# Router logits in four 32-column strips, and a new order for the output projection and the last norm, in a hybrid decoder step on Trainium2

## The chip, the core and the metric

The kernel runs on one core of a Trainium2 chip. The metric is the device time of one launch in microseconds, the median of three runs. The kernel's engines each run their own queue of instructions in order and wait for each other by semaphores: TensorE (matrix products, called PE in the profile, its weight loads PEld), VectorE (DVE), ScalarE (ACT), GpSimd (POOL) and SyncE (SP, which issues most transfers).

## The reference

One layer of a decoder over 544 tokens: a prompt of 512 rows and 8 sampled sequences of 4 rows (32 rows together), 1024 columns. The stretch that the change touches is the end of the mixing part and the router of the mixture of experts:

```python
merged = jax.nn.sigmoid(bg_lru) * out_a + jax.nn.sigmoid(bg_conf) * out_b
x = x + gt1 * (merged @ w_out)
hf = rmsnorm(x, g_ffn) * (1.0 + sc2) + sh2
x = x + gt2 * moe(hf, w_router, b_router, w_gate, w_up, w_down)
...
logits = hf.astype(jnp.float32) @ w_router.astype(jnp.float32) + b_router.astype(jnp.float32)
probs = jax.nn.softmax(logits, axis=-1)
```

There are 16 experts in 4 groups; a token goes to the two best experts of the best group. The router is a 1024 x 16 product in float32.

## The kernel before, in words

The 544 tokens are five row tiles: four of 128 prompt rows and one of 32 sample rows. `TURN = [4, 0, 1, 2, 3]` is the order in which they pass the output projection, so "tile 0" below is the samples and "tile 4" the last prompt rows. The program is written out by hand per engine; there is no scheduler, and the order of each engine's work is the order of its code.

The work loop (line 1378) ends with the eight merged chunks; VectorE multiplies the last one and adds it (lines 1953 and 1955). Then w_out follows. The samples are one product in four 32-row strips (line 1448). Each prompt tile has two halves of 512 columns: a plain float32 half (`w_out_plain`, line 1458) and a split half (`w_out_split`, line 1470), in which merged and w_out are each cut into a high and a low part and three products are summed. ScalarE makes the high parts (`merged_high`, line 1138, and line 1158 for the weights), VectorE the low parts (lines 2021 and 2028).

Per tile there follow: the residual in two halves on VectorE (lines 2057 and 2061), the sum of squares on ScalarE (line 1146), mean, root and a Newton step (lines 2072, 1152 and 1704 to 1707), the norm in two passes (lines 2081 and 2084), the turn of the normed rows on TensorE (`hf_turn`, line 1481), the copies of the turned rows out of PSUM by VectorE (line 2092) and ScalarE (line 1130), half each, and the logits (line 1491): eight products in which the turned rows are the held operand and the router's 16 columns the moving one. In between lie the first weight units of the experts: ScalarE makes a unit's high part (`unit_high`, line 1121), VectorE its low part (`unit_low`, line 2039), and a raw buffer is free for the next load when the low part is done (line 681). `keep_busy` (line 1498) issues products of ones whose result nobody reads.

When all logits are there, VectorE adds the bias (lines 2126 to 2130) and works out the routing (to line 2192); then GpSimd gathers the rows of the first expert.

Some semaphores that the order below names: `out_ps` counts finished halves of w_out, `x1_ok` finished rows of the residual, `hf_sum` normed tiles, `hft_tr` turned tiles, `hft_dve` and `hft_act` their copies, `lg_ps` finished logits.

Of the kernel before, what the change touches and what calls it, by code (L numbers as in the profile page):

```python
# [9 lines left out]
ALU = mybir.AluOpType  # L10
ACT = mybir.ActivationFunctionType
# [14 lines left out]
GC = 4  # L26
# [34 lines left out]
def build(nc, a):  # L61
# [8 lines left out]
    with ExitStack() as ctx:  # L70
# [105 lines left out]
        last_h = carve(region_d, 4352, (D,))  # L176

# [56 lines left out]
        wr = sb("wr", [P, KC, NE])  # L234
        br = sb("br", [P, NE])
# [68 lines left out]
        wt_ps = sem("wt_ps")  # L304
# [25 lines left out]
        samp_ok = sem("samp_ok")  # L330
        conv_ok = sem("conv_ok")
# [43 lines left out]
        rank_ps = sem("rank_ps")  # L375
# [349 lines left out]
        def _(pool):  # L725
# [129 lines left out]
            add_block(KC - 1)  # L855
            pool.wait_ge(w_lo_ok, 18)
# [5 lines left out]
            for i, t in enumerate(TURN):  # L862
                n = TILES[t]
                pool.wait_ge(hf_sum, i + 1)
                g.dma_start(hf_scr[t * P:t * P + n, :], hf[0:n, i % 2, :]).then_inc(hf_store[i % 2], 16)
# [69 lines left out]
        def _(act):  # L935
# [186 lines left out]

            def hft_half(i):

                n = TILES[TURN[i]]
                act.wait_ge(hft_tr, i + 1)
                if i >= 2:

                    act.wait_ge(lg_ps, i - 1)
                s_.activation(hft[:, i % 2, 4:KC, 0:n],  # L1130
                              ps[:, 5, :].rearrange("p (k c) -> p k c", k=4)[:, :, 0:n], ACT.Copy).then_inc(hft_act, 1)
# [15 lines left out]

            def root(i):
# [11 lines left out]
            square_rows(0)  # L1160
            square_rows(1)
            merged_high(2)
            root(0)
            root(1)
            for i in range(2, NT):
                if i == NT - 1:
                    hft_half(2)
                square_rows(i)
                if i < NT - 1:
                    merged_high(i + 1)  # L1170
                else:
                    hft_half(i - 1)
                root(i)
                if i < NT - 1:
                    hft_half(i - 2)
                if i >= 3:
                    unit_high(i - 3)
            s_.activation(spt[:, 1, 0:1], eps_ln[:, :], ACT.Exp)
            hft_half(NT - 1)
# [102 lines left out]
        def _(pe):  # L1282
# [154 lines left out]
            drained(pe, len(work) - 1)  # L1437
            drained(pe, len(work) - 2)
            pe.wait_ge(merged_ok, KC)


            def w_out_samples():

                for h in range(2):
                    pe.wait_ge(wo_full[h], 16)
# [6 lines left out]
            def w_out_plain(i):  # L1452
# [7 lines left out]
                ins.then_inc(out_ps, 1)  # L1460

            def w_out_split(i):
# [4 lines left out]
                for k in range(KC):  # L1467
# [4 lines left out]
                ins.then_inc(out_ps, 1)  # L1472

            def hf_turn(i):
# [5 lines left out]
                for k in range(KC):  # L1480
# [936 lines left out]
```

## Time and profile before

| | us |
|---|---|
| median of three runs | 891.76 |
| the three runs | 886.55, 891.76, 893.41 |
| the profiled execution, its own time | 891.43 |
| its span, first to last instruction | 889.5 |
| TensorE busy | 839.6 (94%) |
| VectorE busy | 680.3 (76%) |
| ScalarE busy | 457.6 (51%) |
| GpSimd busy | 290.1 (33%) |

The mean granted clock of TensorE is 0.992 of 2.4 GHz. The share of busy time is an average over the whole span; the change concerns the stretch from 464 to 540 us. There the chain of waits is the view to read: it goes back from the last instruction of the span, step by step, to what each one waited for. The time between two starts on an engine says more of TensorE than the length of one product, since products overlap.

### The profile page before, as it was taken

Reading aid. Unit: us, or ns where it says so; the run is one execution under the profiler, and the core shown is the slowest. Engines: PE = TensorE matmul, PEld = TensorE weight load, DVE = VectorE, ACT = ScalarE, POOL = GpSimd, SP = SyncE. Lnnn points to the kernel's source line nnn. Section 1 sums busy time; section 2 is a strip of 40 time slices with the busy share of each in tenths; the row PEclk is TensorE's granted clock in tenths of the full one; section 3 lists DMA queues with packets and bytes.
Section 4 is the critical chain, followed back from the end, with each engine's and each line's share of the span. In section 5 each row is a group of like instructions: output and inputs, shape, how many; then the busy total and the mean of one; then the engine's idle time right before and its main releaser. Section 6 shows DMA issues by size and latency. Waiting matters only on the chain.

```text
span 889.5 us, 13732 instructions
## 1 busy us (share of the span) xinstructions
PE 839.6 (94%) x5633; PEld 723.2 (81%) x5633; DVE 680.3 (76%) x962; ACT 457.6 (51%) x422; POOL 290.1 (33%) x220
## 2 busy tenths in 40 slices
PE   2899999999999999999999997899999999999996
PEld 2798888999997999899995666688887877777773
DVE  2438999999978988642026767789989989898866
ACT  5352322233259566821212142477776877777855
POOL 4346758777820000023310002023232345421105
PEclk9999999999999999999999999899999999999999
DMA  9987776632121212132446134789999999999962
GB/s 314 340 274 236 244 263 222 227 99 85 58 96 48 95 48 96 48 114 93 172 171 257 54 118 146 269 293 351 374 363 335 376 360 350 358 364 362 349 211 101
DMA packets 76396, 194.23 MB, mean 218 GB/s; under 512 B 7879, under 2 KB 48967, under 8 KB 65949
## 3 DMA queue, kind: packets, MB, share of 16 engines
q1 hardware_dynamic: 71245, 182.19, 57.4%
q0 software_dynamic: 4944, 10.78, 4.5%
q8 instruction: 45, 0.74, 0.3%
q10 hardware_dynamic: 144, 0.38, 0.1%
q14 instruction: 18, 0.15, 0.0%
HBM read 185.41 MB, written 15.95 MB: 226 GB/s over the span
## 4 chain that ended last, share of the span: by engine, by line
PE 57%; DVE 18%; DMA 14%; ACT 6%; issue 2%; SPq 2%; POOL 1%; DVEq 0%; ACTq 0%
PE ps L1378 40%; DMA ring_a<-in_w_up 9%; DVE slot_c L2039 8%; ACT slot_c L1121 3%; DMA ring_a<-in_w_gate 3%; PE ps L1470 3%; DVE slot_a L2039 3%; PE ps L1458 2%; PE ps L1576 2%; PE ps L1288 2%; SPq L558 2%; DMA region_b<-in_w_ada 1%; DVE region_b L2179 1%; PE ps L1407 1%; PE ps L1338 1%
## 5 line engine op out<-in xcount | busy, mean ns | idle before, releaser
L778 POOL TENSOR_TENSOR w_lo<-ring_a,w_hi 128x2048 fp32r<-128x2048 f32 x23 | 106.4, 4625 | 249.2 <-ACT w_hi L969 249.1
L2039 DVE TENSOR_TENSOR slot_c<-ring_a,slot_c 128x2048 fp32r<-128x2048 f32 x72 | 163.9, 2288 | 20.2 <-ACT slot_c L1121 19.9
L1121 ACT ACTIVATE slot_c<-ring_a 128x2048 fp32r<-128x2048 f32 x72 | 137.3, 1916 | 43.6 <-DMA ring_a<-in_w_gate 27.3
L1378 PE MATMUL ps<-hm_hi,w_hi 128*128 128x272 f32 x720 | 150.4, 290 | 0.0
L1806 DVE SCALAR_TENSOR_TENSOR ps<-region_b,rt,ps 128x512 f32<-128x512 f32 x224 | 148.2, 750 | 0.0
L1378 PE MATMUL ps<-hm_hi,w_lo 128*128 128x272 f32 x720 | 148.1, 288 | 0.0
L1378 PE MATMUL ps<-hm_lo,w_hi 128*128 128x272 f32 x720 | 147.8, 287 | 0.0
L1576 PE MATMUL ps<-slot_c,xgt_hi 128*128 128x512 f32 x384 | 126.7, 400 | 1.8 <-DVE slot_c L2039 1.6
L1378 PEld LDWEIGHTS ps<-hm_hi,w_hi 128*128 128x128 f32 x720 | 111.8, 188 | 14.2 <-issue 13.4
L1378 PEld LDWEIGHTS ps<-hm_lo,w_hi 128*128 128x128 f32 x720 | 112.5, 188 | 0.0
L1378 PEld LDWEIGHTS ps<-hm_hi,w_lo 128*128 128x128 f32 x720 | 112.1, 188 | 0.0
L1576 PEld LDWEIGHTS ps<-slot_c,xgt_hi 128*128 128x128 f32 x384 | 72.3, 188 | 22.3 <-DVE slot_c L2039 5.2
L878 POOL DMA_INDIRECT acc_scr<-region_d,idx_i x14 | 28.0, 2003 | 180.5 <-ACT region_d L1201 180.5
L969 ACT ACTIVATE w_hi<-ring_a 128x2048 fp32r<-128x2048 f32 x32 | 61.1, 1910 | 42.8 <-PE ps L1378 29.1
L1576 PE MATMUL ps<-slot_c,xgt_lo 128*128 128x512 f32 x192 | 76.1, 396 | 0.0
L2039 DVE TENSOR_TENSOR slot_a<-ring_a,slot_a 128x2048 fp32r<-128x2048 f32 x24 | 54.9, 2288 | 12.5 <-ACT slot_a L1121 12.4
L1121 ACT ACTIVATE slot_a<-ring_a 128x2048 fp32r<-128x2048 f32 x24 | 46.0, 1916 | 28.2 <-PE ps L1576 12.4
L1378 PE MATMUL ps<-z_lo,w_hi 128*128 128x272 f32 x256 | 53.5, 290 | 1.0 <-DVE z_hi L1931 0.9
L1595 PE MATMUL ps<-slot_c,act_hi 128*128 128x512 f32 x176 | 51.4, 400 | 1.7 <-DVE slot_c L2039 1.7
L1378 PE MATMUL ps<-z_hi,w_hi 128*128 128x272 f32 x256 | 53.0, 288 | 0.0
L870 POOL DMA_INDIRECT region_d<-hf_scr,idx_i x11 | 38.2, 3477 | 34.8 <-DVE idx_i L2192 32.4
L1576 PE MATMUL ps<-slot_a,xgt_hi 128*128 128x512 f32 x128 | 46.0, 422 | 2.5 <-issue 2.5
(357 smaller groups left out, 1497.5 us busy)
## 6 DMA issues: line engine op xcount, KB each, us to landing
ring_a<-in_w_gate SPq DMA_DIRECT2D x32, 1024.0 KB, 7.8
ring_a<-in_w_up SPq DMA_DIRECT2D x32, 1024.0 KB, 8.3
ring_a<-in_w_down SPq DMA_DIRECT2D x32, 1024.0 KB, 7.1
ring_a<-in_w_in SPq DMA_DIRECT2D x24, 1024.0 KB, 7.0
region_c<-in_w_ada SPq DMA_DIRECT2D x20, 1024.0 KB, 5.7
ring_a<-in_w_conf_o SPq DMA_DIRECT2D x4, 1024.0 KB, 5.1
ring_a<-in_w_lru_o SPq DMA_DIRECT2D x4, 1024.0 KB, 5.1
region_d<-in_w_ada SPq DMA_DIRECT2D x3, 1024.0 KB, 13.1
```

The costliest lines, as they stand in the source:

```text
L558: sp.dma_start(ada_w[b][h], a["w_ada"][0].rearrange("(k p) n -> p k n", p=P) [:, :, h * D + 2 * b * P:h * D + 2 * (b + 1) * P]).then_inc(a ...
L778: g.tensor_tensor(w_lo[:, q % 2], raw[split_at[q] % 2], w_hi[:, q % 2].bitcast(F32), ALU.subtract)\
L870: g.indirect_dma_start(out=xg[s], out_offset=None, in_=hf_scr, in_offset=bass.IndirectOffsetOnAxis(ap=idx_i[:, e:e + 1], axis=0), bounds_c ...
L878: g.indirect_dma_start(out=acc_scr, out_offset=bass.IndirectOffsetOnAxis(ap=idx_i[:, e:e + 1], axis=0), in_=yb[0:CAP, s, :], in_offset=Non ...
L969: s_.activation(w_hi[:, q % 2], raw[n % 2], ACT.Copy).then_inc(w_hi_ok, 1)
L1121: s_.activation(hi_slot(n), raw_slot(n), ACT.Copy).then_inc(unit_hi, 1)
L1378: ins = mm(ps[:, bank(n) + h, 0:HALF], w[:, q % 2, k, m * P:(m + 1) * P], x[:, k, h * HALF:(h + 1) * HALF], start=(k == 0 and w is w_hi an ...
L1470: ins = mm(ps[:, (2 * i - 1) % 4, :], x[:, k, :], w[:, k, :], start=(k == 0 and x is mg_hi and w is wo_hi), stop=(k == KC - 1 and w is wo_lo))
L1576: ins = mm(ps[:, b, :], x[:, 4 * c + k, :], w[:, k, :], start=(c == 0 and k == 0 and x is xgt_hi and w is w_h), stop=(c == 1 and k == 3 an ...
L1595: ins = mm(ps[:, first + h, :], x[:, 2 * c + k, :], w[:, k, h * DE:(h + 1) * DE], start=(c == 0 and k == 0 and x is hi and w is w_h), stop ...
L1806: ch.do(v.scalar_tensor_tensor(dc[:, k, 0:TP] if j == 30 else sums[j % 2], glu[:, k, j:j + TP], rt[:, k, R_CW + j:R_CW + j + 1], sums[j % ...
L2039: v.tensor_tensor(lo_slot(n), raw_slot(n), hi_slot(n).bitcast(F32), ALU.subtract).then_inc(unit_lo, 1)
```

## The change

The logits of a tile are no longer eight products that hold the turned rows. The router's weights are copied into a tile of 32 columns per chunk (`sct`, used long before for the modulation), and the turned rows move: chunk k writes into 32 rows of PSUM, strip k mod 4, so that four strips each get the sum of two chunks. ScalarE copies the four strips out of PSUM, and one product with a 0/1 matrix (`strip_sum`) adds the four strips and turns them back to rows. GpSimd makes the copies and the 0/1 matrix early, in front of one of its splits.

Around it the order changes. The plain half of tile 1 begins ahead of the samples with three of its eight chunks. The split half of tile 4 is cut in two, with sum 1 and strips 2 between. ScalarE makes the high part of the next merged tile ahead of the squares. The last tile's norm is done in halves: the square of each half when its residual is there, the multiplication by the gain ahead of the root, then one pass per half, and the turn of the first half begins ahead of the second half's pass. The copy of the first half of turned tile 3 goes from VectorE to ScalarE. Around the last two tiles 28 products of ones (20 and 8) leave, and 24 come at one place. The semaphores `rank_ps` and `wt_ps` are folded into `idx_ps`.

```diff
+            pool.wait_ge(bd_in, 16 * 6)
+            pool.wait_ge(ada_k, ada_done + 2 * KC)
+            ch.link(g.tensor_copy(sct[:, :, 0:NE], wr[:, :, :]))
+            ch.link(g.tensor_tensor(strip_sum, ident[:, 0:NE], ident[:, CT:CT + NE], ALU.add))
+            ch.link(g.tensor_tensor(strip_sum, strip_sum, ident[:, 2 * CT:2 * CT + NE], ALU.add))
+            g.tensor_tensor(strip_sum, strip_sum, ident[:, 3 * CT:3 * CT + NE], ALU.add).then_inc(wr_ok, 1)
...
+            def strips_copy(i):
+                n = TILES[TURN[i]]
+                act.wait_ge(lgs_ps, i + 1)
+                if i >= 2:
+                    act.wait_ge(lg_ps, i - 1)
+                s_.activation(lgt[i % 2][:, 0:n], ps[:, 7, 256:256 + n], ACT.Copy).then_inc(lgs_sb, 1)
...
+            def square_last_rows(h):
+                t = TURN[NT - 1]
+                act.wait_ge(x1_ok, NT + 1 - h)
+                act.wait_ge(ssq_ok, 2 * NT - h)
+                hs = slice(h * 512, (h + 1) * 512)
+                s_.activation(yb[:, 1, hs], x1[:, t, hs], ACT.Square, accum_out=spt[:, 3, 0:1] if h else ssq[:, t:t + 1])\
+                  .then_inc(ssq_ok, 1)
...
-            def logits(i):
+            def logit_strips(i):
+                n = TILES[TURN[i]]
+                pe.wait_ge(hft_dve, i + 1)
+                for k in range(KC):
+                    if k == GC:
+                        pe.wait_ge(hft_act, i + 1)
+                    j = k % 4
+                    ins = mm(ps[CT * j:CT * (j + 1), 7, 256:256 + n], sct[:, k, :], hft[:, i % 2, k, 0:n],
+                             start=(k < 4), stop=(k >= 4))
+                ins.then_inc(lgs_ps, 1)
+
+            def logit_sum(i):
                 t = TURN[i]
                 n = TILES[t]
-                pe.wait_ge(hft_act, i + 1)
-                pe.wait_ge(hft_dve, i + 1)
-                for k in range(KC):
-                    ins = mm(ps[0:n, 6, t * NE:(t + 1) * NE], hft[:, i % 2, k, 0:n], wr[:, k, :],
-                             start=(k == 0), stop=(k == KC - 1))
-                ins.then_inc(lg_ps, 1)
+                pe.wait_ge(lgs_sb, i + 1)
+                mm(ps[0:n, 6, t * NE:(t + 1) * NE], lgt[i % 2][:, 0:n], strip_sum, start=True, stop=True)\
+                  .then_inc(lg_ps, 1)
...
+            w_out_plain(1, 0, 3)
             w_out_samples()
-            for i in (1, 2):
-                w_out_plain(i)
-                w_out_split(i)
+            w_out_plain(1, 3, KC)
+            w_out_split(1)
+            w_out_plain(2)
+            w_out_split(2)
             pe.wait_ge(last_sb, 3)
             w_out_plain(3)
             hf_turn(0)
             w_out_split(3)
-            logits(0)
+            pe.wait_ge(wr_ok, 1)
+            logit_strips(0)
             hf_turn(1)
             w_out_plain(4)
-            logits(1)
+            logit_sum(0)
+            logit_strips(1)
             hf_turn(2)
-            w_out_split(4)
-            logits(2)
+            w_out_split(4, 0, GC)
+            logit_sum(1)
+            logit_strips(2)
+            w_out_split(4, GC, KC)
             hf_turn(3)
-
-            logits(3)
+            logit_sum(2)
             pe.wait_ge(x1_half, 6)
-            keep_busy(1, 20)
+            keep_busy(1, 24)
+            logit_strips(3)
             hf_turn(4)
-            keep_busy(1, 8)
-            logits(4)
+            logit_sum(3)
+            logit_strips(4)
+            logit_sum(4)
             keep_busy(1, 56)
...
+            def hf_norm_last():
+                t = TURN[NT - 1]
+                dve.wait_ge(ssq_ok, 2 * NT + 1)
+                ch.wait()
+                v.scalar_tensor_tensor(ssq[:, t:t + 1], ssq[:, t:t + 1], 1.0 / D, spt[:, 3, 0:1], ALU.mult, ALU.add)\
+                 .then_inc(rms_ask, 1)
+                dve.wait_ge(rms_sqrt, NT + 1)
+                ch.link(newton(P, t, t + 1))
+                for h in range(2):
+                    hs = slice(h * 512, (h + 1) * 512)
+                    ins = v.scalar_tensor_tensor(hf[:, 0, hs], hf[:, 0, hs], rstd[:, t:t + 1], sh2_bc[:, 0, hs],
+                                                 ALU.mult, ALU.add).then_inc(hf_sum, 1)
```

The order of three engines, where the prediction rests on it. In the rows, `ring_a` is the plain half's weights and `region_c` the merged rows, `slot_c` the split weights, `region_d` the normed and turned rows, `region_b` the residual rows, `ps` PSUM.

TensorE at the opening of w_out, before:

```order
1809 L1378 MATMUL ps<-z_lo,w_hi 128x272 x2
1810 L1378 MATMUL ps<-z_hi,w_lo 128x272 x2
1811 L1448 MATMUL ps<-region_c 32x256 [waits wo_full0,merged_ok,wo_full1,pair_dve]
1812 L1448 MATMUL ps<-region_c 32x256
1813 L1448 MATMUL ps<-ring_a,region_c 32x256 x2
```

and after the change:

```order
1809 L1421 MATMUL ps<-z_lo,w_hi 128x272 x2
1810 L1421 MATMUL ps<-z_hi,w_lo 128x272 x2
1811 L1500 MATMUL ps<-ring_a,region_c 128x512 [waits wo_full1,pair_dve]
1812 L1500 MATMUL ps<-ring_a,region_c 128x512 x2
1813 L1490 MATMUL ps<-region_c 32x256 [waits merged_ok,wo_full0]
```

Three of tile 1's plain products (two passes each) now stand ahead of the samples, and only the samples wait for the last merge (`merged_ok`).

ScalarE from the second root to the last tile, before:

```order
192 L1146 ACTIVATE region_d,ssq<-region_b 128x1024 [waits ssq_ok,x1_ok]
193 L1138 ACTIVATE mg_hi<-region_c 128x1024 [waits out_ps,merged_ok]
194 L1152 ACTIVATE nt<-ssq 128x1 [waits rms_ask]
...
202 L1146 ACTIVATE region_d,ssq<-region_b 128x1024 [waits ssq_ok,x1_ok]
203 L1130 ACTIVATE region_d<-ps 128x512 [waits lg_ps,hft_tr]
204 L1152 ACTIVATE nt<-ssq 128x1 [waits rms_ask]
205 L1121 ACTIVATE slot_c<-ring_a 128x2048 [waits out_ps,unit_full3]
206 L1178 ACT_TABLE_LOAD
207 L1178 ACTIVATE spt<-eps_ln 128x1
208 L1130 ACTIVATE region_d<-ps 128x512 [waits lg_ps,hft_tr]
```

and after the change:

```order
192 L1164 ACTIVATE mg_hi<-region_c 128x1024 [waits out_ps,merged_ok]
193 L1172 ACTIVATE region_d,ssq<-region_b 128x1024 [waits ssq_ok,x1_ok]
194 L1187 ACTIVATE nt<-ssq 128x1 [waits rms_ask]
...
206 L1147 ACTIVATE region_d<-ps 128x512 [waits lgs_ps,hft_tr]
207 L1180 ACTIVATE region_d,ssq<-region_b 128x512 [waits ssq_ok,x1_ok]
208 L1187 ACTIVATE nt<-ssq 128x1 [waits rms_ask]
209 L1137 ACTIVATE region_d<-ps 128x512 [waits lgs_ps,hft_tr]
210 L1130 ACTIVATE slot_c<-ring_a 128x2048 [waits out_ps,unit_full3]
211 L1157 ACTIVATE region_d<-ps 128x128 [waits lg_ps,lgs_ps]
212 L1147 ACTIVATE region_d<-ps 128x512 [waits lgs_ps,hft_tr]
213 L1157 ACTIVATE region_d<-ps 128x128 [waits lg_ps,lgs_ps]
214 L1222 ACT_TABLE_LOAD
```

The high part of merged tile 3 (`mg_hi`) stands ahead of the square; at the end the last square is of 512 columns and stands behind a copy of turned tile 3, and the load of the Exp table stands behind the last strips' copy.

VectorE, the last tile, before:

```order
341 L2057 TENSOR_TENSOR region_d<-ps,region_b 128x512 [waits out_ps]
342 L2061 TENSOR_TENSOR region_b<-region_b,region_d 128x512 [waits x1_half]
343 L2092 COPY region_d<-ps 128x512 [waits lg_ps,hft_tr,x1_ok]
344 L2072 TENSOR_SCALAR ssq<-ssq 128x1 [waits ssq_ok]
...
348 L1707 SCALAR_TENSOR_TENSOR rstd<-nt,rstd 128x1 [waits dve_step]
349 L2081 SCALAR_TENSOR_TENSOR region_d<-region_b,rstd 128x1024 [waits hft_tr,hf_store0,dve_step]
350 L2084 TENSOR_TENSOR region_d<-region_d,region_b 128x1024 [waits hf_dve]
351 L2092 COPY region_d<-ps 128x512 [waits lg_ps,hft_tr]
352 L2039 TENSOR_TENSOR slot_c<-ring_a,slot_c 128x2048 [waits unit_hi]
353 L2126 MEMSET region_b 128x80 [waits hf_dve]
354 L2128 TENSOR_TENSOR region_b<-ps,br 128x64 [waits lg_ps,dve_step]
```

and after the change:

```order
343 L2119 TENSOR_TENSOR region_d<-ps,region_b 128x512 [waits out_ps]
344 L2123 TENSOR_TENSOR region_b<-region_b,region_d 128x512 [waits x1_half]
345 L2157 TENSOR_TENSOR region_d<-region_b 128x512 [waits x1_ok]
346 L2168 SCALAR_TENSOR_TENSOR ssq<-ssq,spt 128x1 [waits dve_step,ssq_ok]
...
350 L1769 SCALAR_TENSOR_TENSOR rstd<-nt,rstd 128x1 [waits dve_step]
351 L2174 SCALAR_TENSOR_TENSOR region_d<-region_d,rstd,region_b 128x512 [waits dve_step]
352 L2174 SCALAR_TENSOR_TENSOR region_d<-region_d,rstd,region_b 128x512
353 L2183 COPY region_d<-ps 128x512 [waits lgs_ps,hft_tr]
354 L2101 TENSOR_TENSOR slot_c<-ring_a,slot_c 128x2048 [waits unit_hi]
355 L2219 MEMSET region_b 128x80 [waits hf_sum]
356 L2221 TENSOR_TENSOR region_b<-ps,br 128x64 [waits lg_ps,dve_step]
```

The copy of turned tile 3 is gone from in front of the mean, and two passes over the whole rows have become two over halves; the copy, the unit's low part and the bias add still follow in that order.

## Rows read from the trace of the kernel before

**Rows 1.** Page, part 5: costliest groups (busy us, mean ns of one, idle before).
```profile
L1121 ACT ACTIVATE slot_c<-ring_a 128x2048 fp32r<-128x2048 f32 x72 | 137.3, 1916 | 43.6 <-DMA ring_a<-in_w_gate 27.3
L1378 PE MATMUL ps<-hm_hi,w_hi 128*128 128x272 f32 x720 | 150.4, 290 | 0.0
L1378 PEld LDWEIGHTS ps<-hm_hi,w_hi 128*128 128x128 f32 x720 | 111.8, 188 | 14.2 <-issue 13.4
```
**Rows 2.** Chain of waits, w_out to the router (start us, length us, what).
```profile
482.35 6.87 PE ps L1458 x16
...
521.43 5.60 PE ps L1470 x24
...
528.72 0.94 PE ps L1481 x8
...
529.73 0.69 DVE region_d L2092
530.42 0.07 DVE ssq L2072
...
531.53 1.30 DVE region_d L2081
...
532.86 1.24 DVE region_d L2084
...
534.13 1.98 PE ps L1481 x8
...
536.83 2.14 DVE slot_c L2039
...
539.15 0.22 DVE region_b L2128
...
540.03 0.28 ACT region_b L1181
```
**Rows 3.** Timeline, TensorE (start us, length us, what, [idle before <-releaser]).
```profile
22.10 1.96 PE L1299 MATMUL ps<-region_d,sct 128*32 128x128 f32 x64
...
59.69 0.41 PE L1378 MATMUL ps<-hm_hi,w_lo 128*128 128x272 f32 x2
60.03 1.06 PE L1288 MATMUL ps<-region_c,sct 128*32 128x512 f32 x8
61.03 0.52 PE L1378 MATMUL ps<-hm_hi,w_hi 128*128 128x272 f32 x2
...
466.02 0.41 PE L1448 MATMUL ps<-region_c 128*32 128x256 f32 x2 [1.73 <-DVE region_d L1953]
...
503.38 0.47 PE L1470 MATMUL ps<-slot_c,mg_hi 128*128 128x512 f32 x1 [1.09 <-issue]
...
509.14 0.68 PE L1491 MATMUL ps<-wr,region_d 128*32 128x16 f32 x16
...
518.58 1.93 PE L1491 MATMUL ps<-wr,region_d 128*128 128x16 f32 x16 [0.88 <-DVE region_d L2092]
```
**Rows 4.** Timeline, VectorE and ScalarE.
```profile
472.03 4.49 DVE L2028 TENSOR_TENSOR slot_c<-region_c,slot_c 128x2048 fp32r<-128x2048 f32 x2
...
502.05 1.23 DVE L2021 TENSOR_TENSOR mg_lo<-region_c,mg_hi 128x1024 fp32r<-128x1024 f32 x1 [2.22 <-ACT mg_hi L1138]
...
503.48 0.26 ACT L1130 ACTIVATE region_d<-ps 128x128 f32<-128x128 f32 x1
...
528.52 1.06 ACT L1146 ACTIVATE region_d<-region_b 128x1024 f32<-128x1024 f32 x1 [6.45 <-DVE region_b L2061]
...
532.54 1.28 ACT L1178 ACT_TABLE_LOAD   x1
```
**Rows 5.** Timeline, GpSimd and the transfer queue of SyncE.
```profile
262.89 4.58 POOL L778 TENSOR_TENSOR w_lo<-ring_a,w_hi 128x2048 fp32r<-128x2048 f32 x1 [17.53 <-ACT w_hi L969]
...
527.91 11.48 SPq L681 DMA_DIRECT2D ring_a<-in_w_gate  x2
```
**Rows 6.** Windows: length, busy by engine, granted clock, DMA share, GB/s.
```profile
533.50:537.00 3.50, 3.01 (x20) 2.55 (x17) 1.44 (x3) 1.12 (x3) 0.53 (x1) 0.52 1.00 419
```

More of the change, by code:

```diff
@@ L176, in build @@
         last_h = carve(region_d, 4352, (D,))
+        lgt = [region_d[:, 8192 + P * s:8192 + P * (s + 1)] for s in range(2)]
         prod = carve(region_e, 0, (TS, NS, 31))
@@ L330, in build @@
         samp_ok = sem("samp_ok")
+        wr_ok = sem("wr_ok")
+        lgs_ps = sem("lgs_ps")
+        lgs_sb = sem("lgs_sb")
         conv_ok = sem("conv_ok")
@@ L1160, in _ @@
             square_rows(0)
+            merged_high(2)
             square_rows(1)
-            merged_high(2)
             root(0)
             root(1)
[L1165 to L1177, printed above, removed]
+            merged_high(3)
+            square_rows(2)
+            root(2)
+            hft_half(0)
+            merged_high(4)
+            strips_copy(0)
+            square_rows(3)
+            root(3)
+            hft_half(1)
+            unit_high(0)
+            strips_copy(1)
+            hft_half(2)
+            square_last_rows(1)
+            strips_copy(2)
+            hft_half(3)
+            square_last_rows(0)
+            root(4)
+            hft_first_half(3)
+            unit_high(1)
+            strips_copy(3)
+            hft_half(4)
+            strips_copy(4)
             s_.activation(spt[:, 1, 0:1], eps_ln[:, :], ACT.Exp)
-            hft_half(NT - 1)
             act.wait_ge(exp_ask, 1)
@@ L1436, in _ @@
                     rows_out(hlast, 0, 33, 2)
-            drained(pe, len(work) - 1)
             drained(pe, len(work) - 2)
-            pe.wait_ge(merged_ok, KC)
+            pe.wait_ge(wo_full[1], 16)
             def w_out_samples():
-                for h in range(2):
-                    pe.wait_ge(wo_full[h], 16)
+                pe.wait_ge(wo_full[0], 16)
+                pe.wait_ge(merged_ok, KC)
                 for k in range(KC):
@@ L1456, in w_out_plain, with w_out_split @@
                     pe.wait_ge(x1_half, 2 * i - 5)
-                for k in range(KC):
+                for k in range(k0, k1):
                     ins = mm(ps[:, 2 * (i - 1) % 4, :], merged[:, k, t * P:(t + 1) * P], wo[1][:, k, :],
                              start=(k == 0), stop=(k == KC - 1))
-                ins.then_inc(out_ps, 1)
-            def w_out_split(i):
+                if k1 == KC:
+                    ins.then_inc(out_ps, 1)
+            def w_out_split(i, k0=0, k1=KC):
                 if i >= 3:
@@ L1466, in w_out_split @@
                 pe.wait_ge(mg_lo_ok, i)
-                for k in range(KC):
+                for k in range(k0, k1):
                     pe.wait_ge(wo_lo_ok, k // GC + 1)
@@ L2061, in residual @@
                 ins = v.tensor_tensor(xh, xh, tmp, ALU.add)
-                if jj == 0:
+                if jj == 0 and i == NT - 1:
+                    ins.then_inc(x1_ok, 1)
+                    dve.wait_ge(x1_ok, NT)
+                elif jj == 0:
                     ch.link(ins)
@@ L2118, in _ @@
             hf_turn(2)
+            gained(1)
+            mean_last_half()
             residual(4, 1)
-            hf_turn(3)
-            hf_norm(4)
+            gained(0)
+            hf_norm_last()
             hf_turn(4)
             unit_low(1)
-            dve.wait_ge(hf_dve, NT)
+            dve.wait_ge(hf_sum, NT + 1)
             ch.link(v.memset(lg, 0.0))
```

52 lines of the change are left out of this document (35 added, 17 removed).

## Prediction

> **What bounds the kernel now.** I read the chain of waits first, from the last product of the work loop to the first expert, then the engines' timelines around each place where the chain leaves TensorE, then the granted clock. From 464 to 527 us the chain is TensorE's: the four w_out tiles, each a plain half of 6.87 us and a split half of 5.60 us [rows 2]. A step takes nothing off this stretch unless it takes work or a gap off TensorE, and the timeline shows three gaps [rows 3]: 1.73 us ahead of the sample rows of w_out (VectorE still multiplies the last merge and adds it), 1.09 us ahead of the split half of tile 3, and 0.88 us ahead of the second logits. Of the second, the row names no engine; but VectorE's mg_lo for that tile had waited 2.22 us for ScalarE's mg_hi and ended at 503.28, just ahead of the restart [rows 4]. The third waits for VectorE's copy of the turned rows.
>
> From 527.03 us, where w_out ends, TensorE is no longer the bound. The chain then goes 12.12 us to the bias add at 539.15: logits and a turn on TensorE, VectorE's copy of turned tile 3 in front of the last norm, the norm's root, two whole-row passes of 1.30 and 1.24 us, the turn of the last tile at 1.98 us, its copy, and the 2.14 us of a weight unit's low part, behind which the bias add is queued [rows 2]. So the last logits have next to nothing to win: VectorE is busy until 539.0 anyway. Behind the bias add everything is one VectorE chain up to the first expert, and the weight units are paced by buffers that it frees: one load of w_gate sat 11.48 us in its queue [rows 5] until the low part of unit 1 was done. So the weight stream shifts with the router's end, and I take what is gained at the bias add through to the end, one for one.
>
> **The change, part by part.**
>
> Opening of w_out: six plain passes now stand ahead of the samples and do not need the last merge. At 6.87/16 = 0.43 us a pass [rows 2] they fill 2.57 us, more than the gap. The gain is 1.73 us less two things. The samples end about 0.85 us later (2.57 - 1.73), so ScalarE's first mg_hi, and VectorE's first mg_lo and wo_lo behind it, end 0.85 us later: the first half of wo_lo near 474.28 + 0.85 = 475.1 (two in 4.49 us from 472.03 [rows 4]). TensorE is there at 476.74 - 1.73, about 475.0 (482.35 less 5.60 is its split start now [rows 2]). So 0.1 to 0.2 us is lost there; I take 1.6 us.
>
> Second gap: ScalarE now makes mg_hi of tile 3 ahead of the square of tile 2. VectorE reaches mg_lo 2.2 us earlier, apart from the shift, against a gap of 1.09. I take all of it; below, nothing.
>
> Third gap: VectorE's copy of turned tile 1 moves ahead of mg_lo, norm 3 and unit 0, and TensorE uses it only after the plain half of tile 4. The 0.88 us go. What is late next is the copy of tile 2. Counted from the end of split 3, VectorE comes to its end after two residual halves (1.49 each: 527.03 to 528.52), two copies (0.69), mg_lo (1.23), norm 3 (1.11 + 1.30 + 1.24) and unit 0's low part (2.14): 11.4 us [rows 2, 4]. TensorE asks for it after strips 0 (0.4), two turns (0.94), a plain half (6.87), sum and strips 1 (0.9), half a split (2.8) and a sum (0.24): 13.1 us (strips and sums as worked out below). 1.7 us to spare.
>
> Strips and sums on TensorE ahead of w_out's end: logits 0 and 1 leave (0.68 and 1.93 us with their tails, 0.5 and 1.8 to the next start [rows 3]); strips 0, 1 and 2 and sums 0 and 1 come. The nearest row is the modulation, which has this very shape (32 columns held, 128 moving, four strips): 64 passes in 1.96 us [rows 3]. Less a tail of 0.27 that is 0.11 us per four, so 0.43 us for the 16 passes of one tile. Entering and leaving the four-strip layout costs too: the eight passes of 60.03 need 0.86 us at 0.43 per round, the next product starts after 1.00, and they began 0.09 late [rows 3]: 0.23 us a visit. Two full tiles at 0.66, the 32-row tile at 0.4, two sums at two passes of 0.12 (1.93/16): 2.2 us, against 2.3 removed. Even. One further visit is w_out's samples, 0.1 to 0.2 us more than now. The sum up to w_out's end is 1.6 + 1.09 + 0.88, and 0.2 for the slow first product after a gap (0.47 against 0.39 us [rows 3]) and its pipeline: 3.8 us; bounds 1.7 (the two later gaps stay) and 4.1.
>
> The tail, from w_out's end. The residual stays 1.49 us (527.03 to 528.52 [rows 2, 4]). The square is of a half only: 1.06 plus its read becomes about 0.70. It stands on ScalarE behind the copy of turned tile 3, which waits for TensorE's turn (0.94 us): 0.15 us late. The gain multiply runs on VectorE beside it, at no cost while the square lasts as long (0.69 against 0.70). Mean, root and Newton steps: 531.53 - 530.42 = 1.11, taken as 1.15. The old 1.30 + 1.24 us of norm become 0.69 for a first half, at S + 4.2, and the turn of that half starts then. VectorE does the second half (0.70) while TensorE turns four blocks, copies (0.69), does unit 1's low part (2.14), then the memset (0.18). That is S + 8.0, against 12.12 now: 4.1 us. The copy of tile 3 (0.69) that stood in front of the norm is ScalarE's now; it delays unit 1's high part, which now ends 2.6 us after the root (0.69 + 1.92 [rows 1]); VectorE needs it 2.9 after (about 0.8 left of the 1.11, two halves, a copy), 0.3 us to spare.
>
> Beside that, TensorE's path: second half turned (0.6), copied by ScalarE (taken as VectorE's 0.69), second strips 0.45, copy out of PSUM 0.26 [rows 4], sum 0.35: 2.4 us from the end of the norm, where VectorE's copy, unit and memset are 3.0. It ends about 0.6 us ahead of VectorE. ScalarE, after its copy at 2.0, loads the Exp table, 1.28 us [rows 4], which stood earlier before, and is ready at 3.5; the exponent now starts 0.88 us behind the add (539.15 to 540.03 [rows 2]), so at 3.9: 0.4 us to spare. Those two are late next, and thin. Bounds for the tail: 2.3 and 4.6.
>
> At no cost: the four small operations on POOL, ahead of a wait in which it idles 17.53 us [rows 5]; its cover is 17 us deep, and four small tiles take less than the one 4.58 us split behind it. The POOL queue's last store goes out one semaphore step later; only the gather after the whole routing needs it. Fillers: the diff takes 28 away and puts 24 in, so four fewer, not 28; they run while TensorE waits.
>
> Sum: 3.8 + 4.1 = 7.9 us on the profiled execution's 891.43: **883.5 us**. That execution lies 0.33 below the median of the three, 891.76.
>
> **Rivals.**
>
> The clock. In the old tail the granted clock fell to 0.50, which is 1.2 GHz, for some 3 us around 535 [rows 6], after TensorE had waited several times, and the turn took 1.98 us where one at 2.4 GHz took 0.94 [rows 2]. The new tail has as many waits. If it falls right at w_out's end: 1.0 us for the turn of tile 3 ahead of the square, and 0.8 for turn, strips and the Exp table behind them: 885.3. Chance 0.14.
>
> Dearer strips. For overlap speaks the modulation row; against, that there all four strips hold the same operand, here four different ones. One after another, 16 passes take 1.7 instead of 0.43: 2.6 us for tiles 1 and 2, about 1.1 for the rest: 887.2. A milder form: each change of layout empties the array, so that a pass's tail (0.29 - 0.12) and a weight load of 0.19 [rows 1, 3] stand alone: 0.35 at each of 8 changes, 2.8 instead of 0.9: 885.4. Chances 0.05 and 0.07. The Trainium skill, "TensorEngine Tiling (Array Packing)", section Key Properties, says that changing the tiling mode drains TensorE; by that rule the milder form holds and the sum would be 885.4. The trace shows only 0.09 and 0.14 us at one visit's two changes; what a change under a full queue of strips costs no run here shows yet.
>
> VectorE becomes the bound in w_out's stage, and gaps two and three stay in another place: 1.97 back, 885.5. Against it, the 1.1 to 1.7 us to spare. Chance 0.09.
>
> Slower than before: the low clock stays on into the experts. At 1.2 GHz a product of 0.233 us (5.60/24 [rows 2]) takes twice that. From 34 such products on the 7.9 us are eaten; one whole expert has 72, 16.8 us: 900.3. For it: fewer fillers, more waits in the tail. Against: the low stretch of now was over after some 3 us. Chance 0.05.
>
> The forecast keeps 0.60.
>
> **Numbers.** The three runs before lie 6.9 us apart, so I put 3.4 us either way on a case. The range runs from the forecast less that, with the upper bound of the tail, to the dearest strips: 879.5 to 888.0. One per cent, 8.9 us, is about what a measurement here can tell: below 882.8 is faster. Of the forecast's 0.60 some 0.28 lies there, of the 885 cases 0.09: 0.37. Slower by over 1% is only the clock rival, most of it: 0.04. Within: 0.59.
>
> **What would show it.** TensorE from the last work item to w_out's end without a gap over 0.3 us, and that end near 523.2. The strips of a full tile within about 0.6 us. The bias add near 531.2, released by the low part of unit 1 and not by the sum or, one step on, by the Exp table. The span behind the bias add equal to now (350.4 us) within 1 us. It is wrong if a gap stays ahead of split 3, if the square waits for the turn of tile 3, if the clock is low in the turn, or if the experts give back what came in, that is if the span behind the add grows.

## The result, and the profile after

The changed kernel took 888.69 us (median of 11 runs, 883.63 to 891.05), the kernel before, beside it, 893.89 (11 runs, 886.55 to 897.64): ratio 0.9936, interval 0.9914 to 0.9959, a gain of 5.7 us with 3.7 to 7.7. The forecast was 883.5 with 879.5 to 888.0; the median lies 0.7 us above the range. The profiled execution of the changed kernel took 883.63 (span 881.8, clock 0.994).

In that execution the steps came nearly as forecast. The chain of waits through w_out (start us, length us, what; line 1500 is the plain half, 1490 the samples, 1513 the split half, 1539 the strips, 1547 the sum, 1528 the turn):

```profile
464.17 2.58 PE ps L1500 x6
466.75 3.63 PE ps L1490 x64
...
475.00 0.14 issue
475.13 5.82 PE ps L1513 x24
...
500.89 5.80 PE ps L1513 x24
506.69 0.26 PE ps L1539 x16
506.95 1.02 PE ps L1528 x8
507.97 6.87 PE ps L1500 x16
514.84 0.13 PE ps L1547
514.98 0.48 PE ps L1539 x14
515.46 1.02 PE ps L1528 x8
516.48 2.78 PE ps L1513 x12
519.26 0.13 PE ps L1547 x2
519.39 0.57 PE ps L1539 x16
519.97 3.00 PE ps L1513 x12
```

The six passes stand directly behind the work loop. One gap is left, ahead of the first split half, of which the chain has the last 0.14 us; in TensorE's timeline it is 0.30 us, where the forecast had 0.1 to 0.2:

```profile
475.13 0.47 PE L1513 MATMUL ps<-slot_c,mg_hi 128*128 128x512 f32 x1 [0.30 <-DVE slot_c L2090]
```

w_out ends at 522.96 (forecast 523.2) where [rows 2] has 527.03. A full tile's strips take 0.48 to 0.57 us.

The tail, from the timelines of VectorE, TensorE and ScalarE (start us, length us, what, [idle before <-releaser]):

```profile
526.44 1.41 DVE L2174 SCALAR_TENSOR_TENSOR region_d<-region_d,rstd,region_b 128x512 f32<-128x512 f32 x2
527.94 0.69 DVE L2183 COPY region_d<-ps 128x512 f32<-128x512 f32 x1
528.54 2.28 DVE L2101 TENSOR_TENSOR slot_c<-ring_a,slot_c 128x2048 fp32r<-128x2048 f32 x1
530.79 0.12 DVE L2219 MEMSET region_b<- 128x80 f32 x1
530.95 0.22 DVE L2221 TENSOR_TENSOR region_b<-ps,br 128x64 f32<-128x64 f32 x1
...
530.08 0.40 PE L1547 MATMUL ps<-wr,region_d 128*128 128x16 f32 x2 [0.40 <-ACT region_d L1157]
...
531.83 0.27 ACT L1224 ACTIVATE region_b<-region_b 128x80 f32<-128x80 f32 x1 [0.29 <-DVE region_b L2235]
```

The bias add starts at 530.95, behind the low part of unit 1 as foreseen; the last sum ends at 530.48, and the exponent waits 0.29 us for VectorE, so the Exp table was in time. [rows 2] has the bias add at 539.15: 8.2 us. The span behind it is 350.85 us, against 350.35. So these two executions lie 7.8 us apart, while the medians lay 5.2 apart; that of the changed kernel is the fastest of its 11. Where the rest went is the question of the experiments.

### The profile page after: what moved, and what is told of

Its sections match the earlier page's. It is cut to its first block, busy times and chain, and to the rows that moved or that the text cites. A ratio compares the mean times of both kernels' runs of the same rounds, so it can differ in the third digit from the quotient of the medians.

```text
span 881.8 us, 13762 instructions
## 1 busy us (share of the span) xinstructions
PE 835.3 (95%) x5639; PEld 715.9 (81%) x5639; DVE 680.4 (77%) x964; ACT 459.6 (52%) x430; POOL 291.6 (33%) x224
## 4 chain that ended last, share of the span: by engine, by line
PE 57%; DVE 17%; DMA 15%; ACT 7%; SPq 2%; issue 2%; POOL 1%; ACTq 0%; DVEq 0%
PE ps L1421 41%; DMA ring_a<-in_w_up 9%; DVE slot_c L2101 8%; DMA ring_a<-in_w_gate 4%; ACT slot_c L1130 3%; PE ps L1500 3%; PE ps L1513 3%; DVE slot_a L2101 2%; PE ps L1638 2%; PE ps L1331 2%; SPq L561 2%; DMA region_b<-in_w_ada 1%; DVE region_b L2272 1%; PE ps L1450 1%; PE ps L1381 1%
## 5 line engine op out<-in xcount | busy, mean ns | idle before, releaser
L2101 DVE TENSOR_TENSOR slot_a<-ring_a,slot_a 128x2048 fp32r<-128x2048 f32 x24 | 54.9, 2287 | 10.2 <-ACT slot_a L1130 10.2
L2015 DVE TENSOR_TENSOR region_e<-ps,region_e 128x544 f32<-128x544 f32 x6 | 4.3, 724 | 57.0 <-PE ps L1421 57.0
```

The lines of the kernel that those rows point to most:

```text
L2101: v.tensor_tensor(lo_slot(n), raw_slot(n), hi_slot(n).bitcast(F32), ALU.subtract).then_inc(unit_lo, 1)
```

## The experiments

Times are medians; the kernel before ran beside each on the same chip. Expectations are as written ahead of each run. "Bias add" and "span behind it" are read from each run's profile. A single profile's times in w_out shift by up to 0.2 us between executions.

**The changed kernel again** (no edit).

> The changed kernel once more, against the kernel before. The profiled pair says that the bias add came 8.2 us earlier and that the span behind it did not change (350.35 and 350.85 us); the medians differ by 5.2 only. Theory A, the level was taken from one execution and the gain passes one for one: the medians of this comparison lie 7 to 8.5 us apart, and the second profile has the bias add within 0.3 us of 530.95 with whatever its span is behind it. Theory B, a part is given back behind the bias add in most executions: again 5 to 6 us apart, and the span behind the bias add is 352 us or more in this profile. Theory C, some executions lose time ahead of the bias add (the clock in the tail): the bias add of this profile lies over 1 us behind 530.95.

Measured: 884.69 (6 runs) against 894.38 (23), ratio 0.9894 (0.9846 to 0.9941). Bias add at 530.80, span behind it 350.40. The medians are 9.7 apart, more than either theory said; theory C did not come in this profile. The interval does not tell A from B.

**A longer wait ahead of the bias add.**

```diff
+            dve.wait_ge(unit_hi, 2)
+            for _ in range(4):
+                ch.link(v.tensor_tensor(lo_slot(1), raw_slot(1), hi_slot(1).bitcast(F32), ALU.subtract))
             unit_low(1)
```

> VectorE makes unit 1's low part five times instead of once, ahead of the bias add, each 2.28 us: four more are 9.1 us, so the bias add comes near 540.1, 0.9 us behind the kernel before, and the load that waits for this low part comes as late. If what is gained or lost at the bias add passes one for one (theory A), the time is 9.1 us over the changed kernel's and 0.9 over the kernel before. If the stages behind it take up a share (theory B, some 30 to 35 in 100), it is 6 to 6.5 us over the changed kernel's and the kernel before is about equal.

Measured: 894.90 (12 runs), 10.2 over the changed kernel and equal to the kernel before (1.0014, 0.9982 to 1.0045). Bias add at 540.50, so 9.7 us later than in the run above. The load behind it was held as well; it sat 16.97 us in its queue where the changed kernel's sat 7.35:

```profile
523.76 16.97 SPq L684 DMA_DIRECT2D ring_a<-in_w_gate  x2
```

That is one for one within the spread of the runs, not 6 to 6.5. Its span behind the bias add is 352.70, 2.3 longer than in the run above, as its first two experts took 33.0 us instead of 30.0.

**The end of the router in another order.**

```diff
             weigh_first()
             index(1, 1)
-            index(2, 0)
...
             xg_turn(0)
+            index(2, 0)
             keep_busy(1, 32)
...
             row_index(1)
-            row_masks(3, 1)
-            row_index(2)
...
             next_low()
             rows_low(0)
+            row_masks(3, 1)
+            row_index(2)
             next_low()
```

> Behind the router VectorE makes the low part of unit 2 ahead of the third expert's masks, then the first expert's rows, and only then the fourth expert's masks and the third's index; TensorE turns the first expert's rows ahead of the third index. The first expert's rows are there at 546.3, its low part at 547.5: the first product of the experts 1.3 us earlier than at 548.92, and the load behind unit 2 as much earlier. One for one: 1.3 us under the changed kernel. If the weight stream, busy at 0.97 to 1.00 from 585 us on, sets the end whatever starts it: 0 to 0.3 us.

Measured: 882.09 (6 runs), 0.9866 (0.9822 to 0.9911). The rows' low part came 1.1 us earlier behind the bias add (15.46 against 16.60), but the first product only 0.4 us (17.56 against 17.92, at 548.52): 32 products of ones stood in front of it and ran at half clock. TensorE's timeline:

```profile
545.29 3.47 PE L1553 MATMUL ps<-ones_b 128*128 128x128 bf16 x32
548.52 0.63 PE L1637 MATMUL ps<-slot_a,xgt_hi 128*128 128x512 f32 x1
```

The second expert's rows then came 31.54 us behind the bias add, 31.73 in the changed kernel's run above. So the edit reached next to nothing; the 2.6 us between the medians (2.3 by the means, 3.9 either way) are within the noise. It was not the weight stream that took the gain back, as the expectation's second case had it.

**The strips undone.**

```diff
-            def logit_strips(i):
...
+            def logits(i):
+                pe.wait_ge(hft_act, i + 1)
+                pe.wait_ge(hft_dve, i + 1)
+                for k in range(KC):
+                    ins = mm(ps[0:n, 6, t * NE:(t + 1) * NE], hft[:, i % 2, k, 0:n], wr[:, k, :],
+                             start=(k == 0), stop=(k == KC - 1))
+                ins.then_inc(lg_ps, 1)
...
-            strips_copy(0)
...
-            logit_sum(0)
```

> The eight products with the turned rows held come back at the places of the strips, without the strips' copies and sums; all other parts of the change stay. In the kernel before such a set took 0.5 us (32 rows) and 1.8 us (128 rows) to the next start. Three of them lie ahead of w_out's end: 4.1 us, where strips and sums now take about 1.7. So w_out's end 2.4 us later, near 525.4, the bias add near 533.4, and one for one 2.4 us over the changed kernel. If the strips win nothing there (the prediction called them even, 2.2 against 2.3, but for two sets): w_out's end within 0.5 us of 522.96.

Measured: 890.98 (12 runs), 0.9955 (0.9923 to 0.9987), 6.3 over the changed kernel. w_out's end at 525.27, 2.3 later; the bias add at 536.62, 5.7 later. The chain of waits around the second and third set of logits (line 1518; 1508 is the turn, 1493 the split half):

```profile
515.27 1.69 PE ps L1518 x16
516.96 0.92 PE ps L1508 x8
517.88 2.80 PE ps L1493 x12
520.68 1.69 PE ps L1518 x16
522.37 2.90 PE ps L1493 x12
```

The rest came in the tail, in TensorE's and VectorE's timelines:

```profile
520.52 1.85 PE L1518 MATMUL ps<-wr,region_d 128*128 128x16 f32 x16
530.35 1.88 PE L1508 MATMUL ps<-ident,region_d 128*128 128x128 f32 x8
532.92 3.60 PE L1518 MATMUL ps<-wr,region_d 128*128 128x16 f32 x16 [0.69 <-ACT region_d L1141]
536.62 0.23 DVE L2187 TENSOR_TENSOR region_b<-ps,br 128x64 f32<-128x64 f32 x1 [2.23 <-PE ps L1518]
```

The clock fell (0.61 from 530 to 532, then 0.50), the turn took 1.88 us and the last logits 3.60 instead of 1.85, and the bias add waited 2.23 us for them. With the old logits TensorE, not VectorE, ends the tail in this execution.

**The kernel before again** (no edit).

> The kernel before once more, for a second profile of it. Its first profiled execution took 891.43 us, and 34 runs of it have a median near 894. If the two or three us lie behind the bias add (theory A: the forecast stood on an execution that was quick there), w_out's end is at 527.0 and the bias add at 539.2 within 0.3 us again, and the span behind the bias add is over 351 us. If they lie ahead of it, the bias add itself moves by over 1 us.

Measured: 898.44, span 896.4. Both parts of the expectation came: the bias add at 540.58, 1.4 later, and a span behind it of 355.82, 5.5 longer. The 1.4 are a fall of the clock inside w_out, directly behind TensorE's waits (us, busy, granted clock, DMA share, GB/s):

```profile
520.00:523.50 3.50, 3.50 (x17) 3.11 (x17) 2.47 (x4) 0.60 (x1) 0.00 (x0) 0.59 0.11 42
```

In the chain of waits the turn there took 1.45 us where [rows 2] has 0.94 for one, and the last split half 6.64 instead of 5.60:

```profile
520.37 1.45 PE ps L1481 x8
521.82 6.64 PE ps L1470 x24
```

**The opening undone.**

```diff
-            w_out_plain(1, 0, 3)
             w_out_samples()
-            w_out_plain(1, 3, KC)
+            w_out_plain(1)
```

> The six plain passes go back behind the sample rows; all else stays. By the prediction's term the 1.6 us of w_out's opening come back: TensorE idle for 1.7 us ahead of the samples, w_out's end near 524.6 and the bias add near 532.55. Rival: the 1.6 us were only moved, as the later stages have slack: the bias add within 0.5 us of 530.95.

Measured: 889.07 (one run). The gap is back, but w_out ends 1.06 us later (524.02) and the bias add comes at 532.02, 1.07 later:

```profile
465.71 0.41 PE L1490 MATMUL ps<-region_c 128*32 128x256 f32 x2 [1.67 <-DVE region_c L2016]
```

Between the two cases: the opening is worth 1.1 to 1.2 us, not 1.6.

**The two later gaps' edits undone.**

```diff
-            merged_high(3)
             square_rows(2)
+            merged_high(3)
...
-            hf_turn(1)
             merged_low(4)
             hf_norm(3)
+            hf_turn(1)
```

> ScalarE's high part of the next merged tile goes back behind the square of tile 2, and VectorE's copy of turned tile 1 behind norm 3; all else stays. By the prediction's terms 1.1 us come back ahead of the split half of tile 3 and 0.9 ahead of the logits of tile 1: w_out's end near 524.9, the bias add near 532.9. Rival: VectorE is now early enough by other parts of the change, and either gap stays away: w_out's end below 524.2.

Measured: 889.99 (one run), w_out's end 523.55, bias add 531.54: 0.6 us later, so the rival. Timelines of TensorE and VectorE:

```profile
501.43 0.47 PE L1513 MATMUL ps<-slot_c,mg_hi 128*128 128x512 f32 x1 [0.67 <-issue]
...
513.66 0.68 DVE L2183 COPY region_d<-ps 128x512 f32<-128x512 f32 x1
```

The second gap returns with 0.67 us. The third does not: even behind norm 3 the copy of turned tile 1 ends at 514.3, before the strips want it at 515.54. The likely reason, from the order alone, is the high part of the next tile, still ahead of the square of tile 3.

**The tail undone.**

```diff
-            gained(1)
-            mean_last_half()
             residual(4, 1)
-            gained(0)
-            hf_norm_last()
+            hf_turn(3)
+            hf_norm(4)
...
-            square_last_rows(1)
             strips_copy(2)
+            square_rows(4)
             hft_half(3)
-            square_last_rows(0)
             root(4)
-            hft_first_half(3)
```

> The last tile's norm goes back to whole rows (one square, two whole passes, one turn), and the copy of turned tile 3 to VectorE ahead of that norm; strips, opening and w_out's order stay. From w_out's end at 522.96 the kernel before's own steps give the bias add at 534.1 with the turn at full clock (12.12 us less the 1.0 us of the slow turn), 535.1 with the slow turn: 3.2 to 4.2 us later than 530.95. If the strips alone had brought the tail's gain, it stays within 1 us of 530.95.

Measured: 890.38 (one run). w_out ended as before it, the bias add came at 534.48, 3.5 us later, with a slow turn again:

```profile
529.56 1.87 PE L1523 MATMUL ps<-ident,region_d 128*128 128x128 f32 x8 [3.02 <-DVE region_d L2141]
```

**The changed kernel a third time** (no edit).

> The changed kernel a third time, for the size of the gain. The forecast's sum was 7.9 us; the comparisons so far gave 5.7 (3.7 to 7.7) and 9.5 (5.3 to 13.8). If 7.9 is what passes to the end, this one lies at 6.5 to 9.5 us as well, with the kernel before near 894 and this one near 886. If the first one was nearer, 4 to 6.5.

Measured: 884.44 (6 runs) against 892.74 (11), 0.9908 (0.9872 to 0.9943): 8.2 us.

**Half of each weight load.**

```diff
-                sp.dma_start(raw_slot(n).rearrange("p (k n) -> p k n", k=src.shape[1]), src)\
+                k = src.shape[1]
+                part = k if n < 8 else k // 2
+                sp.dma_start(raw_slot(n).rearrange("p (k n) -> p k n", k=k)[:, 0:part], src[:, 0:part])\
```

> From the ninth weight unit on each load brings half of the unit only, so the experts' products use stale halves; everything else is the changed kernel. Theory: from the fourth expert on the stage waits for the weight stream (its engines are busy 0.98 of that stretch), whose rate differs between executions, and this sets the level and the spread that the forecast missed. Then the rows' low parts of the experts come 18.4 us apart, as the third one's did in all ten profiles, instead of 231.9 us for twelve: 11 us less, a span behind the bias add near 340, a time near 875, and the runs lie within 4 us of each other. Rival: TensorE and the clock set the stage, and the loads are hidden: the span stays over 348 us and the runs lie 8 to 10 us apart as before.

Measured: 874.73 (6 runs, 873.34 to 875.87). The expert stage in the changed kernel and, below it, with half loads (us, busy and count of PE, PEld, DVE, ACT, POOL, granted clock, DMA share, GB/s):

```profile
585.00:842.00 257.00, 252.37 (x1193) 201.58 (x1192) 231.19 (x240) 191.19 (x135) 81.25 (x26) 1.00 0.98 354
```

```profile
585.00:842.00 257.00, 257.00 (x1232) 209.25 (x1231) 239.20 (x246) 198.49 (x140) 69.92 (x27) 1.00 0.66 202
```

In this stretch TensorE is now never idle, and the twelve experts from the fourth on take 220.3 us, against 231.8. The runs lie 2.5 us apart instead of 7 to 9 (3.3 to 4.4 in the three later kernels with half loads). This is what the theory said: the weight stream sets the level of the expert stage and most of its spread. The times of those twelve, from the start of the fourth expert's rows' low part to that of the sixteenth's:

| execution | twelve experts, us | span behind the bias add, us |
|---|---|---|
| before, first profile | 229.5 | 350.35 |
| before, second profile | 237.8 | 355.82 |
| changed, four profiles | 230.6 to 234.0 | 350.13 to 352.94 |
| half loads, before | 220.5 | 341.61 |
| half loads, changed, two | 220.3, 220.2 | 343.12, 340.09 |

**More products of ones behind the router** (on the third experiment's kernel).

```diff
-            keep_busy(1, 32)
+            keep_busy(1, 36)
...
                     down(e - 1)
+                else:
+                    keep_busy(5, 20)
                 h_turn(e)
```

> The order behind the router of the third experiment, with more products of ones: 36 instead of 32 ahead of the first expert and 20 ahead of its turn, where TensorE stands idle for 1.5 us. The first two experts took 15.1 or 16.7 and 14.9 or 16.4 us, the longer ones with 3 us at a granted clock of 0.5. If these idle stretches bring the clock down, 15.1 and 14.9 come back, up to 3 us under the third experiment's kernel; if the fall comes anyway, equal to it (within 1 us).

Measured: 885.55 (6 runs), 0.9918 (0.9885 to 0.9950); the first two experts 16.1 and 14.9 us, exactly as in the third experiment: nothing won.

**No products of ones at w_out's end.**

```diff
-            keep_busy(1, 24)
```

> The 24 products of ones at w_out's end leave the changed kernel, so TensorE is idle for 2.1 us there instead of 0.9. If they hold the clock up in the tail, it falls to 0.5 near 526 to 529 without them, the strips and turn of the last two tiles take twice their time, and the bias add comes 0.5 to 1.5 us behind 530.95 (VectorE has about 0.5 us to spare). If they do nothing: the bias add within 0.2 us of 530.95.

Measured: 887.27 (one run), bias add at 531.12, 0.17 late, behind the last sum by 0.18. The clock did fall; this window in it and, below, in the changed kernel's first profile:

```profile
528.80:531.00 2.20, 1.80 (x21) 1.00 (x21) 2.14 (x2) 1.41 (x3) 0.00 (x0) 0.50 1.03 395
```

```profile
528.80:531.00 2.20, 1.66 (x31) 1.12 (x30) 2.17 (x3) 1.64 (x3) 0.00 (x0) 1.00 1.07 410
```

So in this execution the clock falls without them, to 0.50, and TensorE's path ends level with VectorE's instead of 0.4 ahead. In all 13 profiles that keep these 24 products together with the strips and the new tail it is 1.00 from 526 to 531 us.

**Half loads in the kernel before, in the changed one, and with the longer wait** (the edits above, combined), and the changed kernel with full loads beside them.

> The kernel before with half loads from the ninth weight unit on (its experts' products use stale halves). The changed kernel with half loads took 874.7 us, its runs within 2.5. If the gain of the bias add (8.2 us; 9.6 where the clock falls inside w_out, as in the second profile of the kernel before) passes whole, this one is 7.5 to 9.5 us slower than that, 882 to 884. If a part is given back behind the bias add whatever the stream does: 5 to 6.5 us, 880 to 881.

> The changed kernel with half loads again, on the chip of this call, to be set against the thirteenth: 874.7 us within 1.

> The changed kernel with half loads and four more low parts of unit 1 ahead of the bias add, 9.1 us by their durations, 9.6 as the second experiment's bias add came later. One for one: 9 to 10.5 us over the fourteenth (with full loads it was 10.2 over the first). With a third given back: 6 to 6.5.

> The changed kernel with full loads against the kernel before, in the same call: if the gain passes whole also through the full stream, 6.5 to 9.5 us; all comparisons together then leave 7 to 8.5. If the stream takes a part of it back: 4 to 6.5, and the thirteenth's gain is larger than this one.

Measured: 882.64 (6 runs, 881.50 to 884.80), 875.92 (6, 872.80 to 877.19), 882.78 (6, 882.00 to 886.29). The changed kernel with full loads: 885.24 (7) against 893.55 (12), 0.9911 (0.9876 to 0.9946): 8.0 us. With half loads the gain is 6.7 by the medians and 7.6 by the means (2.0 either way); with the six runs of the earlier half loads added, 7.8 by the means (1.4). The longer wait costs 6.9 by the medians, 8.4 by the means (2.3 either way), less than the 9 to 10.5 expected. In the profiles it is exact: the bias add at 530.91 and 540.11, and a span behind it of 340.09 us in both. VectorE's timelines of the fourteenth and of the fifteenth:

```profile
530.91 0.22 DVE L2223 TENSOR_TENSOR region_b<-ps,br 128x64 f32<-128x64 f32 x1
```

```profile
540.11 0.22 DVE L2226 TENSOR_TENSOR region_b<-ps,br 128x64 f32<-128x64 f32 x1
```

The fourteenth's runs fall into two groups (872.8 and 873.0; 875.7 to 877.2), about as far apart as one or two falls of the clock of 1.6 us in the first two experts; that this is the cause was not shown run by run.

**Fewer products of ones behind the router** (32 become 12 in the third experiment's kernel).

> The order behind the router of the third experiment with 12 products of ones ahead of the first expert instead of 32. There the first expert's rows were ready at 547.5, but the 32 products took 3.47 us at half clock, to 548.5, so that its first product came 0.2 us earlier than in the changed kernel. With 12 they end near 546.6 even at half clock: the first product at 547.6, 1.1 us earlier than 548.7. If the clock is still low until 548.7, half of that is lost in the first products. So the second expert's rows 0.5 to 1.1 us earlier behind the bias add than the 31.6 us of both earlier profiles, and the median 884 to 885 where the changed kernel has 885.4; the runs' spread hides that much. Rival: the clock falls later instead, inside the first or second expert, and 1.6 us are lost there.

Measured: 884.74 (6 runs) against 896.33 (11), 0.9874 (0.9839 to 0.9909). The first product at 548.11, but the clock was at half in it, and the first two experts took 17.2 and 16.4 us: the rival. The reordered versions (882.09, 885.55, 884.74) are not told apart from the changed kernel; no better version was found.

## Why the forecast missed: the level it was taken from

**The step that failed** is the base of "Sum: 3.8 + 4.1 = 7.9 us on the profiled execution's 891.43", with "I put 3.4 us either way". The difference held in its total, though not in its terms; the number it was taken from did not. The four comparisons of the two unedited kernels and the second look at the kernel before give a mean of 894.0 us for 59 runs before (standard deviation 3.1) and 886.3 for 30 of the changed kernel (2.9): a gain of 7.7, 1.3 either way if the runs count as independent. 891.43 lay 2.6 under the mean; from 894.0 the same sum gives 886.1. So of the 5.2 us between 883.5 and the first comparison's 888.69, 2.5 are the base (891.43 against that comparison's 893.89). The other 2.7 are that its 11 runs lie higher than the other three medians of the changed kernel (884.44 to 885.24), and that stays open: another chip, or chance.

What such a difference of level is made of, the two profiles of the kernel before show. The second took 7.0 us longer: 8.3 in the twelve experts of the weight stream (237.8 against 229.5), 1.4 by the fall of the clock inside w_out and 0.4 elsewhere, less 3.1 in its first two experts. That the runs without a trace differ in the same way is not shown. The time also goes with the clock, though that does not show which of the two drives the other: among the 48 of the 59 runs whose mean granted clock is on record, the 16 at 0.990 or more have a mean of 892.5 us and the 21 at 0.987 or less one of 895.8.

The range, built around the lucky centre, ended too low. Its upper end does not come out of its own working either: the dearest strips stand at 887.2, and 3.4 us either way on that case would have reached 890.6. That the profiled execution of the changed kernel, 883.63, hit the forecast was luck too, being the fastest of its 11 runs.

The trace of the kernel before pointed to it: from 600 to 850 us it moved 346 to 369 GB/s with the DMA engines at 0.97 to 1.00. I read the chain there for what it waited on, not for how steady it is.

**w_out's end.** Forecast 3.8 us, measured 4.07, but the terms missed in both directions. The opening is worth 1.1 to 1.2, not 1.6. The second gap gives 0.6, not 1.09, when its edits alone are undone, and the third is closed twice over. In the chain of the kernel before, the split half of tile 3 ends at 509.22:

```profile
503.38 5.84 PE ps L1470 x24
509.22 0.03 issue
```

From there to w_out's end it is 17.81 us; in the changed kernel, from 506.69 to 522.96, it is 16.27. The forecast had 0.88 of these 1.5 us for the third gap and "even" for the strips, so the strips gained some 0.7. The 2.3 us of old logits in the new places are another comparison, since there the third set, too, stands ahead of w_out's end. A full tile's visit costs 0.13 for the sum ahead, 0.48 to 0.57 for the strips and 0.10 behind, against the old logits in its place (the turn takes 1.02 instead of 0.92, the half split 3.00 instead of 2.90), where the forecast had 0.66 and two passes of 0.12: this term was 0.1 to 0.2 us too high.

**The rival with an emptied array** fell: strips and sums cost 1.9 us ahead of w_out's end, under the forecast's 2.2, where the rival needed more. The Trainium skill, "TensorEngine Tiling (Array Packing)", section Key Properties, says that a change of tiling mode drains TensorE. If it does so here, the trace shows 0.10 us behind a visit against the old logits, and 0.20 against a half split behind a turn (2.80). **The rival with VectorE as the bound** of w_out's stage came only as the 0.30 us ahead of the first split half.

**The tail.** Forecast w_out's end + 8.0, measured + 7.99. Undoing the tail's new form (the norm in halves, the copy on ScalarE) costs 3.5 us, some 0.9 of it the slow turn (1.87 us), and undoing the strips another 3.4 there (5.7 less 2.3), which the forecast had not priced: it saw TensorE's path 0.6 ahead, measured 0.4, but not that the old logits would put it 2.2 us behind, the clock low. The clock rival did not come. The forecast counted the products of ones only as four fewer; the 24 that stay belong to what keeps the clock up there, as the one execution without them shows. They do not do it alone: with them, but with the old logits or the old tail, the clock fell to 0.50.

**Behind the bias add** one for one within these intervals, in both directions and with and without the full stream. The agreement of 350.35 and 350.85 was partly luck, since the same kernel gave 355.82 the second time. The rival of a low clock into the experts came as 1.6 us an expert in the first two, before and after alike, and never as 16.

## What to carry to other kernels

A forecast is a difference and a level, and each has its own error: where a stage moves data at 0.97 of the DMA engines, one profiled execution is one draw of that stage, so take the level from several. To measure a small gain ahead of such a stage, thin the stream out (half loads) until the runs agree. And undo the parts one by one before giving each its share: here the shares at the bias add, 1.1, 0.6, 5.7 and 3.5, add up to 10.9 and not to the 8.2, and with the strips or the new tail undone the clock fell in the tail, so that each of the two shares holds such a fall.

## What the hardware showed

The granted clock fell at places that differ between executions of the same program: once inside w_out under products without a gap (0.59 from 520 to 523.5), and in the first two experts in some (16.7 and 16.4 us) and not in others (15.1 and 14.9). Products of ones can do harm as well: at half clock 32 of them took 3.47 us and stood in front of the first useful product.
